# Seven half-size products for eight in the two token MLPs' first product, and the order of exponentials and copies in attention

### Which function is being tuned?

```python
def first_block(x, c, ctx, c_ctx, ...):
    for l in range(2):
        mod_x = (silu(c) @ w_mod[l] + b_mod[l])[:, None, :]      # shifts, scales, gates: 6 x 1024
        mod_c = silu(c_ctx) @ w_mod[l] + b_mod[l]
        h_x = modulate(rms_norm(x, norm_g[l, 0]), sh1_x, sc1_x)
        ...
        m_x, m_c = mixer(h_x, h_c, ...)                           # softmax attention, 16 heads
        x = x + g1_x * rms_norm(m_x, norm_g[l, 1])
        f_x = squared_relu_mlp(modulate(rms_norm(x, norm_g[l, 2]), sh2_x, sc2_x), w_mlp_in[l], w_mlp_out[l])
        x = x + g2_x * rms_norm(f_x, norm_g[l, 3])
        ...                                                       # the same for ctx in layer 0
# squared_relu_mlp(h, w_in, w_out) = relu(h @ w_in) ** 2 @ w_out, w_in 1024 x 4096, w_out 4096 x 1024
# the attentions are softmax(q k^T + bias or mask) v; some heads have a sink, or take the difference of two softmaxes
```

### What was edited?

The rising products of `L0x` and `L1x` are cut into 16 units. A unit is 256 hidden features, split in 2 x 128, times 1024 input features, split in 2 x 512, times 512 tokens, split in 2 x 256. Eight products of 4 matmuls (128x128 weights, 256 tokens) would give it; here seven do, of sums and differences of the blocks. The sums of the token blocks are made once per stage by VectorE. The four sums of weight blocks of every unit (128x512 each) are made by GpSimd, one of them in place in the slab. Products 1 and 5 are copied out of PSUM by ScalarE, the other five are added out of PSUM by VectorE (128x256 each), and two more sums (128x256) are made by GpSimd; ScalarE then takes the ReLU and the square. The modulation sums of VectorE stand in the same places as before, one slab for a unit. In attention ScalarE takes the exponentials of pair i before it copies the transposed probabilities of pair i-2; it did so after them. The rest moves a few buffers. The diff, cut to its core:

```diff
--- before.py
+++ after.py
@@ -433,7 +434,9 @@
 def side_sums(k, m, n, v):
-    return k.y[:, 3, 0:SLAB_N] if (v if m < 2 else n % 2) else k.mod_sums[:, :]
+    if not (v if m < 2 else n % 2):
+        return k.mod_sums[:, :]
+    return k.junk[:, SLAB_N:] if (m, n) in ((1, 11), *((2, i) for i in range(MOD_SLABS))) else k.y[:, 3, 0:SLAB_N]
 def sp_side(sp, k, tag, slab):
...
+UNITS = FF // (2 * P)
+HC = DC // 2
+class Split:
+    def __init__(self, k, tag):
+        self.k, self.stage, self.uT = k, (tag, "up"), first_uT(k)
+        self.T2, self.T3, self.T4 = (k.y[:, i, :].rearrange("p (c t) -> p c t", t=HALF) for i in range(3))
+        self.B11, self.T1 = k.hT[:, 0:HC, 0:HALF], k.hT[:, 0:HC, HALF:]
+        self.B21, self.B22 = k.hT[:, HC:, 0:HALF], k.hT[:, HC:, HALF:]
+        rest = k.carve(18432, 4 * SLAB_N)
+        self.buffers = [[rest[:, 512:1024], rest[:, 1024:1536], rest[:, 1536:]],
+                        [k.y[:, 3, 0:512], k.y[:, 3, 512:], rest[:, 0:512]]]
+    def blocks(self, u):
+        slab, v = self.k.slab((self.stage, u // 2)), u % 2
+        first, second = slice(v * P, (v + 1) * P), slice(HALF + v * P, HALF + (v + 1) * P)
+        return slab[:, 0:HC, first], slab[:, HC:, first], slab[:, 0:HC, second], slab[:, HC:, second]
+    def sums(self, u):
+        return [b.rearrange("p (c f) -> p c f", f=P) for b in self.buffers[u % 2]]
+    def factors(self, u, i):
+        A11, A12, S3, A22 = self.blocks(u)
+        S1, S2, S4 = self.sums(u)
+        return ((A11, self.B11), (A12, self.B21), (S4, self.B22), (A22, self.T4), (S1, self.T1), (S2, self.T2),
+                (S3, self.T3))[i - 1]
+    def hidden(self, u, i):
+        return self.uT[:, self.block(u, i), :]
+    def block(self, u, i):
+        return u // 2 * 4 + u % 2 + 2 * i
+    def second(self, u):
+        return self.k.junk[:, u % 2 * HALF:(u % 2 + 1) * HALF]
+def split_psum(k, sp, u, i):
+    return k.bank((sp.stage, u, i))[:, 0:HALF]
+def unit_side(tag, u):
+    return side_steps(tag, u // 2)[u % 2:u % 2 + 1] if 0 <= u < UNITS else []
+def pe_split_up(pe, k, tag):
+    sp = Split(k, tag)
+    for u in range(UNITS):
+        pe.wait_ge(*k.ev("slab", (sp.stage, u // 2)))
+        for i in (1, 2, 5, 6, 3, 7, 4):
+            pe_bank(pe, k, (sp.stage, u, i))
+            if i == 5:
+                pe.wait_ge(*k.ev("weight_sums", tag, u))
+            if i in (5, 6, 4):
+                pe.wait_ge(*k.ev("token_sums", tag, {5: 1, 6: 2, 4: 4}[i]))
+            left, right = sp.factors(u, i)
+            for c in range(HC):
+                if u == 0 and i < 3:
+                    pe.wait_ge(*k.ev("modulated", (tag, 2), c + HC * (i - 1)))
+                mm = pe.matmul(split_psum(k, sp, u, i), left[:, c, :], right[:, c, :], c == 0, c == HC - 1)
+            mm.then_inc(*pe.done("split", tag, u, i))
+        if u % 2:
+            k.ev.same(("slab_read", (sp.stage, u // 2)), "split", tag, u, 4)
+        for m, n in unit_side(tag, u - 1):
+            pe_side_columns(pe, k, m, n)
+def act_split_up(act, k, tag):
+    sp = Split(k, tag)
+    def out(u, i, dst):
+        act.wait_ge(*k.ev("split", tag, u, i))
+        act.activation(dst, split_psum(k, sp, u, i), ACT.Copy).then_inc(*act.done("split_out", tag, u, i))
+        k.ev.same(("freed", (sp.stage, u, i)), "split_out", tag, u, i)
+    def squared(u, i, ready):
+        rows, j = sp.hidden(u, i), sp.block(u, i)
+        for event in ready:
+            act.wait_ge(*event)
+        act.activation(rows, rows, ACT.Relu).then_inc(*act.done("relu", sp.stage, j))
+        act.wait_ge(*k.ev("relu", sp.stage, j))
+        act.activation(rows, rows, ACT.Square).then_inc(*act.done("hidden", sp.stage, j))
+    for u in range(UNITS):
+        out(u, 1, sp.hidden(u, 0)[:, 0:HALF])
+        if u > 0:
+            squared(u - 1, 0, [k.ev("split_sum", tag, u - 1, 3)])
+            squared(u - 1, 1, [k.ev("split_sum", tag, u - 1, 4), k.ev("split_last", tag, u - 1)])
+        out(u, 5, sp.hidden(u, 1)[:, HALF:])
+    squared(UNITS - 1, 0, [k.ev("split_sum", tag, UNITS - 1, 3)])
+    squared(UNITS - 1, 1, [k.ev("split_sum", tag, UNITS - 1, 4), k.ev("split_last", tag, UNITS - 1)])
+def pool_split_up(pool, k, tag):
+    sp = Split(k, tag)
+    pool_weight_sums(pool, k, tag, 0)
+    for u in range(UNITS):
+        if u == 0:
+            pool.wait_ge(*k.ev("split", tag, 0, 1))
+        if u + 1 < UNITS:
+            pool_weight_sums(pool, k, tag, u + 1)
+        fifth = sp.hidden(u, 1)[:, HALF:]
+        pool.wait_ge(*k.ev("split_sum", tag, u, 6))
+        pool.wait_ge(*k.ev("split_out", tag, u, 5))
+        pool.tensor_tensor(sp.hidden(u, 0)[:, HALF:], sp.second(u), fifth, ALU.add).then_inc(
+            *pool.done("split_fourth", tag, u))
+        pool.wait_ge(*k.ev("split_fourth", tag, u))
+        pool.wait_ge(*k.ev("split_sum", tag, u, 7))
+        pool.tensor_tensor(fifth, sp.hidden(u, 1)[:, 0:HALF], fifth, ALU.add).then_inc(*pool.done("split_last", tag, u))
+def dve_token_sums(dve, k, tag):
+    sp = Split(k, tag)
+    for c in range(DC):
+        dve.wait_ge(*k.ev("modulated", (tag, 2), c))
+    for i, (out, a, b) in ((3, (sp.T3, sp.B22, sp.T1)), (1, (sp.T1, sp.T1, sp.B11)), (2, (sp.T2, sp.B22, sp.T1)),
+                           (4, (sp.T4, sp.B21, sp.T2))):
+        dve.tensor_tensor(out, a, b, ALU.subtract).then_inc(*dve.done("token_sums", tag, i))
+        dve.wait_ge(*k.ev("token_sums", tag, i))
+def pool_weight_sums(pool, k, tag, u):
+    sp = Split(k, tag)
+    A11, A12, A21, A22 = sp.blocks(u)
+    S1, S2, S4 = sp.sums(u)
+    pool.wait_ge(*k.ev("slab", (sp.stage, u // 2)))
+    if u >= 2:
+        pool.wait_ge(*k.ev("split", tag, u - 2, 7))
+    pool.tensor_tensor(S1, A21, A22, ALU.add).then_inc(*pool.step())
+    pool.wait_ge(*pool.stepped())
+    pool.tensor_tensor(S2, S1, A11, ALU.subtract).then_inc(*pool.step())
+    pool.tensor_tensor(A21, A11, A21, ALU.subtract).then_inc(*pool.step())
+    pool.wait_ge(*pool.stepped())
+    pool.tensor_tensor(S4, A12, S2, ALU.subtract).then_inc(*pool.done("weight_sums", tag, u))
+def dve_split_up(dve, k, tag):
+    sp = Split(k, tag)
+    def added(u, i, out, other, event):
+        dve.wait_ge(*k.ev("split", tag, u, i))
+        dve.wait_ge(*event)
+        dve.tensor_tensor(out, split_psum(k, sp, u, i), other, ALU.add).then_inc(*dve.done("split_sum", tag, u, i))
+        k.ev.same(("freed", (sp.stage, u, i)), "split_sum", tag, u, i)
+    def last_sum(u):
+        low = sp.hidden(u, 1)[:, 0:HALF]
+        added(u, 4, low, low, k.ev("split_last", tag, u))
+    for u in range(UNITS):
+        if u > 0:
+            last_sum(u - 1)
+        for m, n in unit_side(tag, u - 2):
+            dve_mod_columns(dve, k, m, n)
+        for m, n in unit_side(tag, u):
+            dve_side_sums(dve, k, m, n)
+        first, fourth, second = sp.hidden(u, 0)[:, 0:HALF], sp.hidden(u, 0)[:, HALF:], sp.second(u)
+        if u >= 2:
+            dve.wait_ge(*k.ev("split_fourth", tag, u - 2))
+            dve.wait_ge(*k.ev("split_sum", tag, u - 2, 7))
+        added(u, 6, second, first, k.ev("split_out", tag, u, 1))
+        dve.wait_ge(*k.ev("split_sum", tag, u, 6))
+        added(u, 2, first, first, k.ev("split_out", tag, u, 1))
+        added(u, 3, fourth, fourth, k.ev("split_fourth", tag, u))
+        added(u, 7, sp.hidden(u, 1)[:, 0:HALF], second, k.ev("split_out", tag, u, 5))
+    last_sum(UNITS - 1)
@@ -1236,9 +1429,6 @@
         act.wait_ge(*event)
     for step in range(n_pairs + 3):
         moving = 2 <= step < n_pairs + 2
-        if moving:
-            for g in pairs[step - 2].moved():
-                copy_low(act, k, hd, tag, step - 2, pairs[step - 2], g)
         if step < n_pairs:
             i, p = step, pairs[step]
             for g in range(2):
@@ -1252,6 +1442,9 @@
                     k.ev.same(("freed", ("attention", tag, 2 * g + b)), "probs", tag, i, g)
                 if p.sinks[g] is not None:
                     act.activation(st[:, 3:4], p.sinks[g][0], ACT.Exp, bias=st[:, 1:2]).then_inc(*act.done("sink", tag, i, g))
+        if moving:
+            for g in pairs[step - 2].moved():
+                copy_low(act, k, hd, tag, step - 2, pairs[step - 2], g)
         if moving and pairs[step - 2].S > 512:
             i, p = step - 2, pairs[step - 2]
             w = (p.S - 512) * len(p.moved())
...
-    pe_mlp_up(pe, k, "L0x", T_X)
+    pe_split_up(pe, k, "L0x")
-    pe_mlp_up(pe, k, "L1x", T_X)
+    pe_split_up(pe, k, "L1x")
...
-    act_mlp(act, k, "L0x", T_X)
+    act_split_up(act, k, "L0x")
-    act_mlp(act, k, "L1x", T_X)
+    act_split_up(act, k, "L1x")
...
-    dve_residual(dve, k, (tag, "down"), (tag, "g2"), tiles, k.y, x, then, after_first)
+    dve_residual(dve, k, (tag, "down"), (tag, "g2"), tiles, m, x, then, after_first)
...
-    dve_mlp_down(dve, k, "L0c", TT_C, k.cx, none)
+    dve_token_sums(dve, k, "L0x")
+    dve_mlp_down(dve, k, "L0c", TT_C, k.cx, none, y2)
```

(40 more changed lines are left out.)

### What does the profiler show before the change?

How to read it: one execution, slowest core, us unless ns; L and a number is a source line. 1 busy time by engine, 2 the same in 40 slices (tenths; PEclk the granted TensorE clock), 3 DMA queues, 4 the chain that set the end, 5 groups by cost and what they waited for, 6 DMA issues and landing times.

```text
span 3575.0 us, 38218 instructions
## 1 busy us (share of the span) xinstructions
PE 3337.4 (93%) x16028; PEld 1889.0 (53%) x16028; DVE 1186.3 (33%) x2735; ACT 618.2 (17%) x1480; POOL 150.2 (4%) x187
## 2 busy tenths in 40 slices
PE   7997879999999999789999999998889999999998
PEld 3544656844444455564444444563356566656655
DVE  2325674743440021582110022467332212121211
ACT  2203642101000011462000021252110000000001
POOL 1100000000000010000000010032100000000000
PEclk9998999999999999899999999999989999999999
DMA  8421003753551122111221121101279999999997
GB/s 340 177 102 60 1 1 118 280 221 137 216 210 71 59 106 90 40 37 47 85 80 71 71 84 51 62 24 48 78 292 427 427 427 427 427 427 427 427 427 314
DMA packets 49659, 662.70 MB, mean 185 GB/s; under 512 B 6064, under 2 KB 6603, under 8 KB 9617
## 3 DMA queue, kind: packets, MB, share of 16 engines
q1 hardware_dynamic: 46960, 653.14, 45.3%
q0 software_dynamic: 2528, 7.13, 0.7%
HBM read 658.14 MB, written 2.10 MB: 185 GB/s over the span
## 4 chain that ended last, share of the span: by engine, by line
PE 79%; DMA 9%; DVE 8%; ACT 3%; issue 2%; POOL 0%; SPq 0%; DVEq 0%; POOLq 0%; ACTq 0%
PE psum L130 75%; PE psum L133 4%; DMA slab<-in_w_up 3%; ACT region L136 2%; DVE stats L152 2%; DMA region<-in_w_up 1%; DMA hT<-in_w_up 1%; DVE region L139 1%; DMA region<-in_w_down 1%; DMA slab<-in_w_mod 1%; DMA slab<-in_w_down 1%; DVE region L149 1%; DMA slab<-in_w_gate 1%; DMA hT<-in_w_gate 1%; DVE psum L139 1%
## 5 line engine op out<-in xcount | busy, mean ns | idle before, releaser
L130 PE MATMUL psum<-slab,region 128*64 128x256 f32 (+1 forms) x3744 | 854.5, 458 | 27.8 <-DMA slab<-in_w_down 14.5
L130 PE MATMUL psum<-hT,slab 128*128 128x512 f32 (+1 forms) x1956 | 746.7, 542 | 8.2 <-DVE hT L139 7.8
L130 PEld LDWEIGHTS psum<-slab,region 128*64 128x64 f32 (+1 forms) x3744 | 428.0, 156 | 436.9 <-issue 327.4
L130 PEld LDWEIGHTS psum<-hT,slab 128*128 128x128 f32 x1956 | 371.8, 192 | 362.1 <-issue 336.9
L130 PE MATMUL psum<-slab,hT 128*128 128x512 f32 (+2 forms) x1408 | 556.8, 552 | 1.0 <-DVE hT L146 1.0
L136 ACT ACTIVATE region<-psum 128x512 f32<-128x512 f32 (+2 forms) x408 | 164.8, 427 | 1646.3 <-PE psum L130 1329.2
L130 PE MATMUL psum<-region 128*64 128x256 f32 (+8 forms) x2532 | 362.7, 394 | 81.5 <-ACT region L136 65.4
L130 PEld LDWEIGHTS psum<-slab,hT 128*128 128x128 f32 x1408 | 262.2, 193 | 267.5 <-issue 262.6
L130 PEld LDWEIGHTS psum<-region 64*128 64x128 f32 (+3 forms) x2532 | 245.4, 167 | 175.1 <-ACT region L136 79.4
L133 PE MATMUL psum<-ident,region 128*128 128x128 f32 x1176 | 188.3, 292 | 18.8 <-DVE region L149 11.4
L139 DVE TENSOR_TENSOR region<-region 128x512 f32<-128x512 f32 (+7 forms) x187 | 89.7, 505 | 340.3 <-ACT region L136 338.6
(11 more groups left out here) (222 smaller groups left out, 2340.7 us busy)
## 6 DMA issues: line engine op xcount, KB each, us to landing
slab<-in_w_gate SPq DMA_DIRECT2D x38, 2048.0 KB, 29.2
slab<-in_w_down SPq DMA_DIRECT2D x37, 2048.0 KB, 28.3
slab<-in_w_up SPq DMA_DIRECT2D x35, 2048.0 KB, 26.7
slab<-in_w_mod SPq DMA_DIRECT2D x24, 2048.0 KB, 10.2
slab<-in_w_mlp_in SPq DMA_DIRECT2D x24, 2048.0 KB, 7.9
slab<-in_w_mlp_out SPq DMA_DIRECT2D x24, 2048.0 KB, 7.7
slab<-in_w_in SPq DMA_DIRECT2D x21, 2048.0 KB, 7.9
region<-in_w_up SPq DMA_DIRECT2D x20, 2048.0 KB, 24.4
```

The lines of the kernel that those rows point to most:

```text
L130: return self.real.matmul(out, lhsT, rhs, start=start, stop=stop) if self.real else Dry()
```

### How fast was the old version?

| what | before |
|---|---|
| median of 3 runs | 3576.72 us |
| the profiled execution, its own time | 3576.9 us |
| its span in the trace | 3575.0 us |
| TensorE matmul busy | 3337.4 us (93%) |
| VectorE busy | 1186.3 us (33%) |
| ScalarE busy | 618.2 us (17%) |
| GpSimd busy | 150.2 us (4%) |
| chain that ended last | PE 79%, DMA 9%, DVE 8%, ACT 3% |
| rising product of `L0x`, from the start of its first matmul | from 829 us |
| rising product of `L1x` | from 1672.7 us |

### What was expected?

TensorE, never idle in both rising products, was taken to set their time by its columns. From 3576.7 us, less 56 for columns, plus 20 for edges, less 14 for attention, came 3527; predicted 3525 us, 3503 to 3550 in 8 of 10 cases.

### What happened to the run time?

Faster: a run takes 1.2% less time than it did.

The kernel after takes 3533.51 us (median of 4 runs, 3532.63 to 3536.8) against 3576.88 us before (4 runs, 3576.56 to 3579.1): 43.4 us less, ratio 0.9879, 95% interval 0.9862 to 0.9896. The profiled execution took 3536.8 us, with a span of 3534.3 us; it is the slowest of the four, and differs from the median by 3.3 us.

What follows compares the result with a forecast made beforehand.

Steps and rivals of the forecast that it cites:

- The columns: Both rising products: 896 records of 256 columns at 0.216 us replace 512 of 512; 27.9 us less per stage, 56 us in both.
- the losses at the edges: Starts, slab waits and ends of the two rising products: TensorE waits there, 20 us in sum.
- attention: Attention steps with two copies: exponentials first save 0.75 us in each of 16; 14 us in all.
- Units at TensorE's pace: Rising products, per unit: TensorE needs 12.1 us, VectorE 8.1, GpSimd 7, so units should run at TensorE's pace.
- GpSimd's first weight sums in `L0x`: Start of `L0x`: sums start only after the context stream's last norm, so TensorE waits some 6 us at product 5.
- VectorE's token sums ahead of the gate's columns in `L1x`: Start of `L1x`: four token sums, up to 1.7 us each, delay the columns TensorE waits for: 6 us.
- Modulation slabs a microsecond late for each pair of units: Rising products: a unit pair's modulation slab waits for the weight slab's buffer, 1 us for each of six pairs.
- The tails: Tails of the rising products: they cost 2 us more.
- Layer 1's attention: Attention steps with one copy or double score banks: exponentials first save little there.
- The rival by which the missing gain was lost inside the units: Layer 0's units: sums would hide much of an added eighth product, that kernel staying under 3575 us; no chance given.

### Why was the prediction right, and which of its terms were off?

The main cause of the gain is what was forecast: TensorE has fewer columns to stream in the two rising products, and it was the engine that set their time. With an eighth product added to each of the 32 units the kernel took 3588.7 us, 55.2 us more, and the added columns, 2 x 16 x 8 records of 0.2158 us, are 55.2 us. The forecast was 3525 us, with 3503 to 3550 us; 3533.5 us was measured against 3576.9 us before. The columns gave 3 us less than forecast, the losses at the edges were 3 us larger, and attention gave 1 us less.

- **The columns, 56 us forecast: 52.7 us by the paces.** The pace of the narrow records was taken as 0.216 us and is 0.2158. The stage before was taken from a group's busy time of 221.4 us, and is 219.7 us by its starts. This term was too large by 3 us. Half of the wide record's 0.4292 us is 0.2146, so a narrow record carries 1.2 ns more than its half. The Trainium skill, "TensorE: Matmul & The Clock Gate", section "Wait — 56ns, not 53.3ns?", states a fixed cost of about 2.5 ns for each matmul on top of its columns at 2.4 GHz; the two paces, both taken at a granted clock of 1.00, agree, since 2 x 0.2158 - 0.4292 is 2.4 ns.
- **Units at TensorE's pace, since VectorE and GpSimd have time to spare: right in the main.** The eighth product cost its full 27.6 us in `L1x` and 25.9 us in `L0x`. But the count of VectorE's work went by 8 modulation operations a unit at 0.75 us each. The first unit of `L0x` has 16, and beside GpSimd's sums one of them took up to 1.76 us.
- **GpSimd's first weight sums in `L0x`, 6 us forecast: 8.1 us of waiting and 2.6 us of half clock behind it.** That the sums start only after the last norm was right. The size missed twice: each sum took 1.59 to 1.71 us beside VectorE's modulation operations, for 1.27 us alone, and the clock was not in the sum. With those sums made early the stage took 4.4 us less, not all of it, since VectorE's 16 modulation operations then held the banks and TensorE waited 4.6 us for one.
- **VectorE's token sums ahead of the gate's columns in `L1x`, 6 us forecast: 7.4 us.** With the columns made first the kernel took 3526.1 us. The four sums took 5.0 us (1.22 to 1.23 us each, for at most 1.7 forecast) and the wait itself was 5.7 us (6.3 for 0.6); again the half clock behind it was missing from the sum.
- **Modulation slabs a microsecond late for each pair of units, 6 us forecast: at most 1.6 us.** The way was right and the price was not. The slabs came late for VectorE, which waited 20.6 us in all for them, but most of that it made up. In four units behind such a wait TensorE's second product started 0.14 to 0.52 us late, in a fifth 0.13 us late behind modulation operations slowed by GpSimd. That the late slab is to blame is read from the trace; no run takes it away alone.
- **The tails, 2 us forecast: 1.1 us**, one wait of 1.3 us for ScalarE at the start of the lowering product of `L0x`, where the kernel before waited 0.2 us.
- **Attention, 14 us forecast: 13.3 us**, measured with its order changed alone (3564.5 us for 3577.8). A step with two copies became 0.74 us shorter, for 0.75 forecast. That the sum came out is in part luck: fourteen such steps gave 10.3 us of the 14.2 us of layer 0, another 5.0 us came where the pipeline fills, which the forecast didn't treat apart, and 1.6 us were given back behind the last scores, where the clock fell. Layer 1's attention, put at about nothing, became 1.0 us slower: TensorE's transposes there wait for ScalarE's copies 16 times, 6.5 us in all, where before they waited 2.5 us for VectorE.

So 52.7 us of columns, less 22.6 us of edges, and 13.3 us of attention give the 43.4 us. The edges were forecast at 20 us in sum, but with another make-up: 6 us for late slabs that cost at most 1.6, nothing for a clock that costs about 5 us, and nothing for VectorE and GpSimd slowing each other. Of the 22.6 us, `L0x` has 13.7 (8.1 wait, 2.6 clock, 1.1 tail, 1.6 late banks, and 0.3 left over) and `L1x` 8.9 (5.8 for the gate's columns, 1.0 for a norm that VectorE works out beside GpSimd's first weight sum, 2.1 clock). That the 20 us came so near is luck in part.

The rival by which the missing gain was lost inside the units, because VectorE and GpSimd slow each other, holds for at most 1.7 of the 22.6 us, though they do slow each other.

### What carries over to other kernels?

When fewer products are bought with sums on other engines, check the steady state by the paces, and then the first unit: what is made ahead in the steady state is made in the open there, and the starts of the two stages took about 20 of the 52.7 us. A wait of TensorE of 6 to 8 us cost 2 to 3 us more than its length here, as the clock was at half behind it. In an engine's queue, put the short operation that TensorE waits for ahead of the long ones (7.4 us for one line moved), and the one that frees a resource (the exponential, which frees the score bank) ahead of one that doesn't.

### What did the runs show of the hardware that was not expected?

VectorE's `scalar_tensor_tensor` of 128x512 from SBUF took 0.75 us alone and 1.63 to 1.76 us while GpSimd added blocks of the same size, and GpSimd's sums went from 1.27 us to between 1.59 and 1.71 us. VectorE's adds that read one operand from PSUM stayed at 0.42 us, beside GpSimd's sums too (the one at 841.15 us in the trace after). Over the steady units of `L0x`, 836 to 1032 us, the trace after has (busy us, mean ns | idle):

```profile
L150 DVE SCALAR_TENSOR_TENSOR junk<-slab,vecs,junk 128x512 f32<-128x512 f32 x44 | 50.1, 1138 | 1.5
L150 DVE SCALAR_TENSOR_TENSOR modulation_sums<-slab,vecs,modulation_sums 128x512 f32<-128x512 f32 x44 | 35.7, 812 | 1.6
...
L140 DVE TENSOR_TENSOR region<-psum,region 128x256 f32<-128x256 f32 x47 | 19.9, 424 | 25.3 <-POOL region L140 20.0 <-PE psum L131 4.7
```

The operation takes 748 ns on average in the kernel before, and 1138 ns in the units where it meets GpSimd's sums. The Trainium skill, "SBUF — State Buffer", section "Who interferes with whom", states that a VectorE instruction with two SBUF inputs contends with a GpSimd instruction that reads SBUF, and that one with at most one SBUF input does not, outside the two-port modes. The traces agree for the two-input operation and for the sums out of PSUM. By the exclusive lock of that section a pair would take the sum of the two, an estimate of 0.75 + 1.27 = 2.02 us from the durations here; in fact the pairs followed each other every 1.67 us (GpSimd's starts at 821.66, 823.22, 825.00), so the measurement shows a partial overlap.

An operation with a single tensor from SBUF was held up as well: the `tensor_scalar` of 128x512 in the norm of `L1x` took 1.48 us when it started 0.06 us behind a weight sum of GpSimd, and 0.49 us in the kernel before. This delayed TensorE by 1.0 us. No row shows in which mode it ran.
